# Gated MLP: ten of eleven up groups as native float32 matmuls with stationary weights, one convolution per group, two products per down matrix half

## What was changed

Group 0 of the up product and the 22 down units stay split; the 40 units of groups 1 to 10 are used as they were loaded. For them the activations are multiplied by the norm's factor beforehand, and the weights are stationary (128 x 128), with 96 columns of activations streamed (66 tokens and padding from the next block), so that the channels come out on the partitions. A sum with a full matrix of ones gives the norm's factor on all partitions. GpSimd makes one low part in four, VectorE three. The convolution of a group is done for its four blocks at once, as products and sums with broadcast taps. For the down product the high and the low part of the activations stand side by side as 128 stationary columns, so that two products replace three; the two halves of the partitions are added at the end.

```diff
+SPLIT_MLP = [m for m, (kind, n) in enumerate(MLP) if kind == "down" or n < GROUP_UNITS]
+SPLIT_NO = {m: i for i, m in enumerate(SPLIT_MLP)}
+AHEAD = 8
+SPLIT_AT = {}
+for s_, m_ in enumerate(SPLIT_MLP):
+    if s_ >= GROUP_UNITS:
+        SPLIT_AT.setdefault(SPLIT_MLP[s_ - MLP_SLOTS] if s_ >= GROUP_UNITS + MLP_SLOTS else m_ - AHEAD, []).append(m_)
+ON_POOL = SPLIT_MLP[GROUP_UNITS - 1::GROUP_UNITS]
+ON_VECTOR = [m for m in SPLIT_MLP if m not in ON_POOL]
...
 # TensorE
+                for k in range(KD):
+                    mm = nc.tensor.matmul(ps[:, 7, 0:OWN], ones[:], own_sq[:, k, :], start=(k == 0), stop=(k == KD - 1))
+                mm.then_inc(sem("n2_sum"), 1)
+            def up_native(m, g, i):
+
+                wait_loaded(pe, MLP[m])
+                if g == 1:
+                    pe.wait_ge(sem("n2_rooted"), 5)
+                elif g >= 2:
+                    pe.wait_ge(sem("ff_conv"), (g - 1) * CONV_STEPS)
+                blocks = GROUP // P
+                for kk in range(KD // GROUP_UNITS):
+                    k = i * KD // GROUP_UNITS + kk
+                    for j in range(blocks):
+                        mm = nc.tensor.matmul(ps[:, 2 + g % 2, j * WIDE:(j + 1) * WIDE],
+                                              unit_tile(MLP[m], kk * blocks + j), h2_n_flat[:, k * OWN:k * OWN + WIDE],
+                                              start=(k == 0 and j == 0), stop=(k == KD - 1 and j == blocks - 1))
+                return mm
...
-                    pe.wait_ge(sem("ff_u_lo"), n + 1)
+                    pe.wait_ge(sem("ff_u_lo"), n // GROUP_BLOCKS + 1)
+                    both = ff_u_parts[:, n, :, :].rearrange("p s t -> p (s t)")
                     for part in range(2):
-                        mm = mlp_products(ps[0:OUT_TOKENS, 4 + part, :], m, (ff_u_hi[:, n, :], ff_u_lo[:, n, :]),
-                                          part * GROUP, n == 0, n == FF_BLOCKS - 1)
+                        cols = slice(part * GROUP, (part + 1) * GROUP)
+                        nc.tensor.matmul(ps[:, 4 + part, :], both, mlp_hi[:, SPLIT_NO[m] % MLP_SLOTS, cols],
+                                         start=(n == 0), stop=False)
+                        mm = nc.tensor.matmul(ps[:, 4 + part, :], both, mlp_lo[:, SPLIT_NO[m] % MLP_SLOTS, cols],
+                                              start=False, stop=(n == FF_BLOCKS - 1))
...
-                if m == 1:
+                if m == 0:
                     second_norm()
-                if m % GROUP_UNITS == 0 and 1 <= m // GROUP_UNITS <= GROUPS:
-                    turn_up(m // GROUP_UNITS - 1)
+                if m == GROUP_UNITS:
+                    turn_up()
...
 # VectorE
+            def convolve(g):
+                blocks = 2 * GROUP_BLOCKS
+                src = ps[:, 2 + g % 2, 0:blocks * WIDE].rearrange("p (q t) -> p q t", t=WIDE)
+                at = PARAM["ffn_taps"] + g * blocks * FFN_TAPS
+                taps = prm[:, at:at + blocks * FFN_TAPS].rearrange("p (q i) -> p q i", i=FFN_TAPS)
+                total = ff_conv[:, g % 2, :, :]
+                if g >= 2:
+                    dve.wait_ge(sem("ff_u"), g - 1)
+                for i in range(FFN_TAPS):
+                    one = taps[:, :, i:i + 1].broadcast_to([P, blocks, OUT_TOKENS])
+                    if i:
+                        if i >= 2 or g:
+                            dve.wait_ge(sem("ff_conv"), g * CONV_STEPS + 2 * i - 1)
+                        nc.vector.tensor_tensor(ff_tap[:], src[:, :, i:i + OUT_TOKENS], one, ALU.mult
+                                                ).then_inc(sem("ff_conv"), 1)
+                        dve.wait_ge(sem("ff_conv"), g * CONV_STEPS + 2 * i)
+                        nc.vector.tensor_tensor(total, total, ff_tap[:], ALU.add).then_inc(sem("ff_conv"), 1)
+                    else:
+                        nc.vector.tensor_tensor(total, src[:, :, 0:OUT_TOKENS], one, ALU.mult
+                                                ).then_inc(sem("ff_conv"), 1)
...
+                    nc.vector.reciprocal(r_rows[:], r_rows[:]).then_inc(sem("n2_rooted"), 1)
+                    dve.wait_ge(sem("n2_rooted"), 4)
+                    nc.vector.tensor_tensor(blocks_of(h2_n_flat, KD), h2[:],
+                                            r_rows[:].unsqueeze(1).broadcast_to([P, KD, OWN]), ALU.mult
+                                            ).then_inc(sem("n2_rooted"), 1)
...
             dve.wait_ge(sem("kv_done"), len(KV) + len(MLP))
-            nc.vector.tensor_copy(y_out[:, 1, :], ps[0:OUT_TOKENS, 5, :]).then_inc(sem("y_ready1"), 1)
+            nc.vector.tensor_copy(y_low[:, 1, :], ps[OUT_TOKENS:P, 5, :]).then_inc(sem("y_low1"), 1)
+            for part in range(2):
+                dve.wait_ge(sem(f"y_low{part}"), 1)
+                nc.vector.tensor_tensor(y_out[:, part, :], ps[0:OUT_TOKENS, 4 + part, :], y_low[:, part, :], ALU.add
+                                        ).then_inc(sem(f"y_ready{part}"), 1)
```

More of the change, by code:

```diff
@@ L207 @@
 MLP_SLOTS = 6
-ON_POOL = [m for m in range(len(MLP)) if m % 2]
-ON_VECTOR = [m for m in range(len(MLP)) if m not in ON_POOL]
+SPLIT_MLP = [m for m, (kind, n) in enumerate(MLP) if kind == "down" or n < GROUP_UNITS]
[7 more added lines that the diff above has]
+ON_VECTOR = [m for m in SPLIT_MLP if m not in ON_POOL]
 USED_NO = {u: n + 1 for n, u in enumerate([u for u in UNITS if u[0] != "kv" and u not in MLP])}
@@ L322, in build_trunk @@
         r_norm2 = sb(ctx, "r_norm2", [OWN, 1])
-        ff_conv = sb(ctx, "ff_conv", [P, 4, 2, OUT_TOKENS])
-        ff_silu = sb(ctx, "ff_silu", [P, 4, OUT_TOKENS])
+        ff_conv = sb(ctx, "ff_conv", [P, 2, 2 * GROUP_BLOCKS, OUT_TOKENS])
+        ff_tap = sb(ctx, "ff_tap", [P, 2 * GROUP_BLOCKS, OUT_TOKENS])
+        ff_silu = sb(ctx, "ff_silu", [P, 2, GROUP_BLOCKS, OUT_TOKENS])
         h2_hi = sb(ctx, "h2_hi", [P, KD, OWN], F32R)
         h2_lo = sb(ctx, "h2_lo", [P, KD, OWN], F32R)
+        h2_n_flat = sb(ctx, "h2_n", [P, KD * OWN + OWN_PAD])
+        r_rows = sb(ctx, "r_rows", [P, OWN])
         mlp_hi = sb(ctx, "mlp_hi", [P, MLP_SLOTS, UNIT], F32R)
-        up_tok = sb(ctx, "up_tok", [OWN, 2, GROUP])
+        up_tok = sb(ctx, "up_tok", [OWN, GROUP])
         y_out = sb(ctx, "y_out", [OUT_TOKENS, 2, D // 2])
+        y_low = sb(ctx, "y_low", [OUT_TOKENS, 2, D // 2])
         ff_u = sb(ctx, "ff_u", [P, FF_BLOCKS, OUT_TOKENS])
-        ff_u_hi = sb(ctx, "ff_u_hi", [P, FF_BLOCKS, OUT_TOKENS], F32R)
-        ff_u_lo = sb(ctx, "ff_u_lo", [P, FF_BLOCKS, OUT_TOKENS], F32R)
+        ff_u_parts = sb(ctx, "ff_u_parts", [P, FF_BLOCKS, 2, OUT_TOKENS], F32R)
         mlp_lo = sb(ctx, "mlp_lo", [P, MLP_SLOTS, UNIT], F32R)
@@ L410, in build_trunk, with group_blocks @@
         UNIT_USED = sem("unit_used")
-        def blocks_of_group(g):
-            return range(g * GROUP_BLOCKS, (g + 1) * GROUP_BLOCKS) if 0 <= g < GROUPS else ()
+        def group_blocks(g):
+            return slice(g * GROUP_BLOCKS, (g + 1) * GROUP_BLOCKS)
+        CONV_STEPS = 2 * FFN_TAPS - 1
         def wait_low(engine, m):
-            if m in ON_POOL:
+            if m not in SPLIT_NO:
+                engine.wait_ge(sem("kv_done"), len(KV) + m + 1)
+            elif m in ON_POOL:
                 engine.wait_ge(sem("w_lo"), len(KV) + ON_POOL.index(m) + 1)
@@ L486, in split_low @@
         def split_low(engine, ops, m):
-            engine.wait_ge(sem("w_hi"), len(KV) + m + 1)
+            slot = SPLIT_NO[m] % MLP_SLOTS
+            engine.wait_ge(sem("w_hi"), len(KV) + SPLIT_NO[m] + 1)
             place, i = PLACE[MLP[m]]
-            return ops.tensor_tensor(mlp_lo[:, m % MLP_SLOTS, :], UNIT_PLACES[place][:, i * UNIT:(i + 1) * UNIT],
-                                     mlp_hi[:, m % MLP_SLOTS, :].bitcast(F32), ALU.subtract)
+            return ops.tensor_tensor(mlp_lo[:, slot, :], UNIT_PLACES[place][:, i * UNIT:(i + 1) * UNIT],
+                                     mlp_hi[:, slot, :].bitcast(F32), ALU.subtract)
         @block.sync
@@ L552, in _ @@
             pool.dma_start(sel_raw[:], selects).then_inc(sem("selects_loaded"), 16)
-            nc.gpsimd.memset(v_tok[64:TP, :, :], 0.0).then_inc(sem("v_tok_zeroed"), 1)
-            pool.wait_ge(sem("v_tok_zeroed"), 1)
+            nc.gpsimd.memset(v_tok[64:TP, :, :], 0.0).then_inc(sem("pool_start"), 1)
+            pool.wait_ge(sem("pool_start"), 1)
             for rows in (n_hl, g_hl, b_hl):
-                nc.gpsimd.memset(rows[2 * R_GRP:P, :].bitcast(F32), 0.0).then_inc(sem("rows_zeroed"), 1)
-            pool.wait_ge(sem("rows_zeroed"), 3)
+                nc.gpsimd.memset(rows[2 * R_GRP:P, :].bitcast(F32), 0.0).then_inc(sem("pool_start"), 1)
+            pool.wait_ge(sem("pool_start"), 4)
             def solve_after(j):
@@ L706, in spread @@
             def spread(select, rows):
-                pe.wait_ge(sem("rows_zeroed"), 3)
+                pe.wait_ge(sem("pool_start"), 4)
                 for half in range(2):
@@ L992, in mlp_products @@
                 hi, lo = x
```

(89 more changed lines are left out.)

## What the kernel has to compute

```python
h = rmsnorm(h_res, norm2_g[l])                        # (528, 1024)
up = causal_dwconv(h @ w_up[l], ffn_conv_w[l])        # w_up (1024, 5632), 3 taps over tokens
u_gate, u_val = jnp.split(up, 2, axis=-1)             # 2816 each
h_res = h_res + (jax.nn.silu(u_gate) * u_val) @ w_down[l]   # w_down (2816, 1024)
return h_res[:, N_META:]
```

## The kernel as it stood

| what | before |
|---|---|
| median of 3 runs | 574.31 us (572.41 to 576.31) |
| profiled execution, its time | 574.51 us |
| profiled execution, span of the slowest core | 572.5 us (cores 568.3 to 572.5) |
| mean granted TensorE clock of that core | 0.927 |
| busy share of the span: PE, DVE, ACT, POOL | 88%, 65%, 39%, 34% |

### Profiler output for the unedited kernel

The page is one execution under the profiler, slowest core; times in us unless marked ns, Lnnn a source line. Parts: engine busy times, 40 slices in busy tenths (PEclk is TensorE's granted clock), DMA queues, the critical chain, the costliest instruction groups (busy, mean ns, idle before and its releaser), DMA issues.

```text
span 572.5 us, 9614 instructions; the slowest of 8 cores (568.3 to 572.5 us)
## 1 busy us (share of the span) xinstructions
PE 505.6 (88%) x3900; PEld 447.2 (78%) x3900; DVE 372.4 (65%) x650; ACT 223.7 (39%) x365; POOL 197.4 (34%) x141
## 2 busy tenths in 40 slices
PE   0399999999999999999579898999989988878986
PEld 0299999999999999989558788999989644444543
DVE  3853884473176545679966442798414499999995
ACT  4555425242542442530113421111230677656651
POOL 1742312213113122248860020000031486556674
PEclk9999999999999999999777855899898999888989
DMA  8905333633333534344000643000697999866300
GB/s 232 310 2 165 128 118 107 203 115 124 121 122 104 172 99 129 104 109 148 11 19 22 191 132 131 18 2 1 199 330 266 334 330 317 297 241 230 138 1 18
DMA packets 32160, 83.59 MB, mean 146 GB/s; under 512 B 12067, under 2 KB 12067, under 8 KB 32117
## 3 DMA queue, kind: packets, MB, share of 16 engines
q1 hardware_dynamic: 26072, 80.55, 42.5%
q10 hardware_dynamic: 5693, 1.15, 1.1%
q0 software_dynamic: 352, 1.28, 0.7%
HBM read 81.62 MB, written 1.36 MB: 145 GB/s over the span
## 4 chain that ended last, share of the span: by engine, by line
PE 57%; DVE 32%; issue 4%; DMA 3%; ACT 3%; ACTq 0%; SPq 0%; DVEq 0%; POOLq 0%
PE ps L609 19%; PE ps L661 8%; DVE mlp_lo L490 7%; PE ps L962 7%; DVE ff_conv L1810 4%; DVE ff_u_lo L1830 3%; DVE tanh_out L457 3%; DVE conv_out L461 2%; PE ps L893 2%; PE ps L917 2%; PE ps L866 2%; PE ps L875 2%; PE ps L619 2%; PE ps L928 2%; DVE ff_conv L1807 2%
## 5 line engine op out<-in xcount | busy, mean ns | idle before, releaser
L564 POOL TENSOR_TENSOR w_lo<-ring,w_hi 128x1024 fp32r<-128x1024 f32 x24 | 58.1, 2422 | 149.0 <-ACT w_hi L1054 148.9
L609 PE MATMUL ps<-h_hi,w_hi 128*128 128x268 f32 (+1 forms) x384 | 83.7, 300 | 1.4 <-POOL w_lo L564 1.4
L609 PE MATMUL ps<-h_lo,w_hi 128*128 128x268 f32 (+1 forms) x384 | 79.8, 290 | 0.0
L609 PE MATMUL ps<-h_hi,w_lo 128*128 128x268 f32 (+1 forms) x384 | 79.8, 290 | 0.0
L661 PE MATMUL ps<-h_own,ring 128*128 128x66 f32 (+1 forms) x576 | 68.1, 272 | 0.0
L661 PEld LDWEIGHTS ps<-h_own,ring 128*128 128x128 f32 x576 | 67.5, 192 | 0.0
L609 PEld LDWEIGHTS ps<-h_hi,w_hi 128*128 128x128 f32 x384 | 61.7, 193 | 2.3 <-POOL w_lo L564 1.5
L609 PEld LDWEIGHTS ps<-h_lo,w_hi 128*128 128x128 f32 x384 | 61.2, 192 | 0.0
L609 PEld LDWEIGHTS ps<-h_hi,w_lo 128*128 128x128 f32 x384 | 61.2, 193 | 0.0
L490 POOL TENSOR_TENSOR mlp_lo<-ring,mlp_hi 128x1024 fp32r<-128x1024 f32 x10 | 25.3, 2535 | 101.2 <-ACT mlp_hi L1321 101.2
L1497 DVE SCALAR_TENSOR_TENSOR conv_out<-ps,prm,conv_out 128x528 f32<-128x528 f32 x48 | 36.6, 763 | 19.0 <-ACT conv_out L1114 18.0
(11 more groups left out here) (279 smaller groups left out, 1068.2 us busy)
## 6 DMA issues: line engine op xcount, KB each, us to landing
ring<-in_w_units SPq DMA_DIRECT2D x86, 512.0 KB, 5.0
late<-in_w_units SPq DMA_DIRECT2D x8, 2048.0 KB, 10.3
m_mem<-in_w_units SPq DMA_DIRECT2D x4, 2048.0 KB, 9.5
v_mem<-in_w_units SPq DMA_DIRECT2D x4, 1536.0 KB, 9.7
x_in<-in_x_t SPq DMA_DIRECT2D x4, 528.0 KB, 7.9
x_t_blocks<-tri_solved SPq DMA_DIRECT2D x6, 96.0 KB, 3.9
sel_raw<-in_selects POOLq DMA_DIRECT2D x1, 512.0 KB, 10.2
small_raw<-in_w_small SPq DMA_DIRECT2D x1, 384.0 KB, 11.0
```

Source lines behind the costliest of these rows:

```text
L564: nc.gpsimd.tensor_tensor(w_lo[:, u % 2, :], ring[:, slot, :], w_hi[:, u % 2, :].bitcast(F32), ALU.subtract).then_inc(sem("w_lo"), 1)
L609: mm = nc.tensor.matmul(out[:, half, :], a(s, k), x[:, k, HALO - halo + half * HL:HALO + (half + 1) * HL], start=start and n == 0, stop=st ...
```

## Expected

TensorE was taken as bound less by itself than by its feeding with split weights; up stage ending near 528 us, down units 25 us to 553, adding and storing 5 to 558, time 2 above; predicted 559 us, range 549 to 568.

## Measured

Faster: a run takes 1.2% less time than it did.

The changed kernel takes 567.60 us (median) against 574.31 us for the kernel before, run beside it. The ratio is 0.9883, with a 95% interval of 0.9847 to 0.9918: faster, by 0.8 to 1.5%. The profiled execution took 567.86 us.

What follows compares the result with a forecast made beforehand.

Steps and rivals of the forecast that it cites:

- The step that failed: Down stage: ScalarE's 1.05 us for each high part sets the pace, with waits about 1.1 us, 25 us for 22 units.
- the first down matmul: End of the up stage: group 0 done at about 454 us, 40 native units 74 us, so near 528 us.
- the output's end: End of the span: down units to 553 us, then some 5 us for adding the halves and storing, 558 us.
- the time above the span: Whole kernel: the measured time lies 2 us above the span.
- the native unit's price: Up stage, eight native matmuls a unit: 1.85 us taken for a mixture, 40 units 74 us, bound by TensorE.
- the rival of a lower clock: Native up units: granted clock at the lower row throughout, 2.42 us a unit, 97 us, time 583 us; slower given 0.04.
- The 1.70: Native up unit at full clock: out product's 47 records in 5 us, so 16 take 1.70 us.
- A down unit's TensorE work: Down stage: a unit falls to four matmuls, 0.92 us at 0.23 us spacing.

## Review

### Why the prediction was wrong

The forecast was 559 us, about 15 us faster; measured were 567.60 us, 6.7 us or 1.2% faster. The direction was right and the gain less than half of what was said. (The forecast's own terms add up to 560 us: a span of 558 and 2 us above it.)

**Wrong: the down stage.** In this stage, from the first down matmul to the copy of the output, a unit's weights are split: ScalarE makes the high part, VectorE or GpSimd the low part, the rest. The step that failed is that ScalarE's 1.05 us for a high part would set the pace, with waits 1.1 us a unit and 25 us for 22 units. The stage took 33.8 us on the slowest core, 8.8 us more, and that is about the whole miss: the first down matmul came 1.3 us earlier than said, and the output's end and the time above the span came within 0.5 us. The term put at nothing is that VectorE and GpSimd shut each other out there. A VectorE subtraction of 128 x 128 that takes 0.28 us alone took 2.5 us when it began inside a GpSimd split, and GpSimd's last split took 6.94 us instead of 2.4, until VectorE's run of subtractions had ended. TensorE waited 3.4 us for it, and its last twelve matmuls then ran at a granted clock of 0.50, 0.43 us apart instead of 0.23, 2.4 us more. With every low part made on VectorE the stretch was 25.3 us and the kernel took 557.13 us; with only the last part moved there, 28.5 us and 562.24 us.

That 25.3 us is what was forecast is luck. ScalarE set the pace in neither run: six of the 22 high parts were made before the stage began, and it was busy 16.8 us of 33.6, and 16.4 of 25.3 with all low parts on VectorE. There TensorE's own work, 88 matmuls at 0.23 us and 2 us for the residual, comes to 22 us, and its waits were for VectorE.

The forecast took each engine's duration of an instruction as its own. Rows of the kernel before already spoke against that (groups of instructions by shape, 420 to 573 us: busy us, mean ns | idle before):

```profile
L490 DVE TENSOR_TENSOR mlp_lo<-late,mlp_hi 128x1024 fp32r<-128x1024 f32 x13 | 25.1, 1937 | 0.5 <-ACT mlp_hi L1321 0.5
L1830 DVE TENSOR_TENSOR ff_u_lo<-ff_u,ff_u_hi 128x64 fp32r<-128x64 f32 x22 | 18.4, 876 | 0.0
```

A split that takes 1.21 us at its shortest took 1.94 in the mean, and a subtraction of 64 columns that takes 0.21 us at its shortest took 0.88 in the mean and 2.45 at most.

The Trainium skill, "SBUF — State Buffer", section "Who interferes with whom", says that "a DVE instruction with two SBUF inputs contends with a GpSimd instruction that reads SBUF", and the section "SBUF: two separate sides" that the loser blocks for the other's whole instruction. This case's trace agrees: 0.28 us against 2.5, with the end 0.15 us behind GpSimd's, and an addition of two SBUF inputs of 0.425 us that took 1.93 beside GpSimd's splits, while a product with one input in PSUM stayed at 0.424.

**Near in the number, in part by luck: the native unit's price.** The forecast took 1.85 us for a mixture of 1.70 us at full clock and 2.42 at a lower one, both from the out product. There was no mixture: the granted clock was 1.00 throughout, so the rival of a lower clock did not come about, and a unit took 1.79 us. The 1.70 was a misreading, as the row at full clock gives 1.79 too; a price too low and a slow clock that did not come made up for each other. The first down matmul came at 526.7 us, where 528 was said.

**The cause of the gain, shown in part.** The up stage gave 3.1 us of it on the slowest core, and these are the 40 native units'. With their splits gone, VectorE was busy 32.7 us of the stage's 80.6 where it had been busy 75.7 of 83.7, and TensorE was busy in every one of the native units' 72.0 us. The gain is small because a native unit costs TensorE more than a split one: 1.79 us against 1.4, where the stage before had taken 1.90 us a unit, waits included. The down stage gave 5.4 us, and what carries these is not settled (below). Two parts of the change do not carry the gain: with the convolution taken back to block by block the changed kernel took 565.05 us, and with three down products again 565.13 us, no slower than with them. The kernel before with convolution and gating once a group alone was slower than before, by 1.2% (0.7 to 1.8).

**Without effect here: two products instead of three.** A down unit's TensorE work did fall, by two matmuls of 0.23 us, 10 us in all, but TensorE was not what the stage waited for. With three products TensorE was busy 32.6 of 32.7 us; with two the stage took 33.8. This holds beside GpSimd's splits only: with all low parts on VectorE the stage took 25.3 us, less than the 32.6 us that three products keep TensorE busy, so there two products should be worth some 7 us. That is an estimate from these two runs; the pair was not run.

**Not settled.** The down stage is 5.4 us shorter than before, also with three products (32.7 against 39.3 us), and doing things once a group in the kernel before left it at 39.0 us or more. That GpSimd makes 5 of the 22 low parts instead of 11 fits it, but no run changed that share alone in the kernel before, and none had the native units alone. Nor was a version tried that keeps GpSimd's splits and gives VectorE only inputs from PSUM.

### What to carry to other kernels

Before adding a second engine to share a load, look at whether both read two SBUF inputs in the same stretch; the durations of a small instruction, spread from 0.28 to 2.5 us, show it in the trace. Here the helper cost 8.5 us of a stage of 33.8, and doing the work on one engine was faster than sharing it. When a change empties one engine, price the next stage from its chain of dependent instructions, not from one engine's time for one instruction, and look at the last unit of a helper first, because nothing hides its lateness. A count of records in a window holds those that only reach into it; take the pace from the starts.

### What the runs showed of the hardware that was not expected

GpSimd's blocked split did not always get in between VectorE's back-to-back subtractions. The last one stood from 548.03 to 554.97 us, while VectorE began four more instructions within its wait and the last of them ended at 552.77. But the split of 536.34 us got in behind the one subtraction that it met: it took 3.26 us, and it was VectorE's next that waited (the two took 4.53 us instead of 2.35). The Trainium skill, "SBUF — State Buffer", section "SBUF: two separate sides", says that whichever starts first gets the pair for the whole instruction. These rows agree for two instructions, but in a run of them the engine that held it kept it once and lost it once; what decides that was not found.

The cores of the changed kernel lie 10 us apart (555.3 to 565.4 us), those before 4 us (568.3 to 572.5). The dies' median spans fell by 11.5 and 12.1 us, the slowest core by 7.1. Part of this arises in the down stage, 29.5 us on core 1. The rest arises ahead of the changed stages: of the 9.9 us between cores 0 and 2, 7.2 lie ahead of the first addition of the two branches. From there, through the out product, to the first up matmul it took 24.5 us on core 0, with the granted clock at 0.66 in 430 to 435 us, and 21.9 us on core 2, where it stayed at 1.00 from 414 to 445 us. Before the change it took 24.0 us or more on every core, but the kernel before with only the convolution and gating done once a group also had 21.9 us on two cores, so the native units are not needed for it. What sets that drop was not found.
